# A hybrid attention and gMLP layer on 8 cores: the last w_down tile in two transfers, the final scaling and stores in column halves

## The edit

The last load of w_down is issued as two transfers, one per half of the inner layer, with a semaphore each, and `down(10)` waits for the second only ahead of r = 1. The final scaling is split by column halves of `out_row` (0 to 255 on VectorE, 256 to 511 on ScalarE). Each store takes all 128 partitions of one column half, in 128 pieces of 1 KB, where it took 64 partitions in pieces of 2 KB. Each store waits for its own half of the scaling.

```diff
+        def quarters(q):
+
+            out = t["out"]
+            return bass.AP(out.tensor, out.offset + q * 256, [[HALF, 2], [D, OWN], [1, 256]])
...
-                if (kind, i) == ("kv", 0):
+                if (kind, i) == ("d", FT - 1):
+
+                    for s in range(2):
+                        sp.dma_start(place[:, s, :], src[:, s, :]).then_inc(last_landed[s], 16)
+                elif (kind, i) == ("kv", 0):
...
-            sp.wait_ge(fin, 1)
-            sp.dma_start(t["out"][:, 0:HALF], out_row[0:OWN, :]).then_inc(out_landed, 16)
+            sp.wait_ge(fin_left, 1)
+            sp.dma_start(quarters(0), out_row[:, 0:256]).then_inc(out_landed, 16)
             sp.wait_ge(out_landed, 32)
...
-            a.wait_ge(fin, 1)
-            a.dma_start(t["out"][:, HALF:D], out_row[OWN:P, :]).then_inc(out_landed, 16)
+            a.wait_ge(rs_3_ready, 1)
+            a.wait_ge(gained, 2)
+            a.activation(out_row[:, 256:512], out_row[:, 256:512], ACT.Copy, scale=rs_3).then_inc(fin_right, 1)
+            a.wait_ge(fin_right, 1)
+            a.dma_start(quarters(1), out_row[:, 256:512]).then_inc(out_landed, 16)
...
-            dve.tensor_scalar(out_row[:, :], out_row[:, :], rs_3, None, ALU.mult).then_inc(fin, 1)
+            dve.tensor_scalar(out_row[:, 0:256], out_row[:, 0:256], rs_3, None, ALU.mult).then_inc(fin_left, 1)
...
             def down(c):
-                wait_landed(pe, "d", c)
+                if c < FT - 1:
+                    wait_landed(pe, "d", c)
                 for r in range(2):
+                    if c == FT - 1:
+                        pe.wait_ge(last_landed[r], 16)
```

More of the change, by code:

```diff
@@ L214, in hybrid_layer @@
         first_landed = sem("first_landed")
+        last_landed = [sem("last_low_landed"), sem("last_high_landed")]
         gain_landed, rel_landed, mask_landed, smalls_landed = (sem("gain_landed"), sem("rel_landed"),
@@ L251, in hybrid_layer @@
         act_turned, act_ready, half_done = sem("act_turned"), sem("act_ready"), sem("half_done")
-        gained, ss_3_ready, ss_3_done, ms_3_ready, rs_3_ready, fin = (
-            sem("gained"), sem("ss_3_ready"), sem("ss_3_done"), sem("ms_3_ready"), sem("rs_3_ready"), sem("fin"))
+        gained, ss_3_ready, ss_3_done, ms_3_ready, rs_3_ready, fin_left, fin_right = (
+            sem("gained"), sem("ss_3_ready"), sem("ss_3_done"), sem("ms_3_ready"), sem("rs_3_ready"),
+            sem("fin_left"), sem("fin_right"))
         block = ctx.enter_context(nc.Block())
```

## The computation

```python
def reference(x, ...):
    ...
    x = x + y @ w_out[l]
    h = rms_norm(x, norm_ffn[l])
    x = x + (jax.nn.silu(h @ w_gate[l]) * (h @ w_up[l])) @ w_down[l]
    return rms_norm(x, norm_final)
```

## Where the time went without the edit

| what | before |
|---|---|
| time, median of 3 runs | 172.19 us (172.04 to 172.23) |
| the profiled execution's own time | 171.88 us |
| its span on the slowest core (core 3) | 170.1 us |
| spans of the 8 cores | 168.3 to 170.1 us |
| PE busy | 154.1 us (91%) |
| ACT busy | 50.9 us (30%) |
| DVE busy | 56.2 us (33%) |
| DMA over the span | 52.15 MB, mean 307 GB/s |

### Profiler output for the unedited kernel

One profiled execution on the slowest core, in us unless ns is written; L12 is line 12 of the kernel. 1 busy time (PEld: TensorE's weight loads), 2 busy tenths in 40 slices (PEclk: granted clock), 3 DMA queues, 4 the chain that ended last, 5 costly groups with the idle time before them and its releaser, 6 DMA issues.

```text
span 170.1 us, 2291 instructions; the slowest of 8 cores (168.3 to 170.1 us)
## 1 busy us (share of the span) xinstructions
PE 154.1 (91%) x900; PEld 94.4 (55%) x900; DVE 56.2 (33%) x106; ACT 50.9 (30%) x83; POOL 36.0 (21%) x58
## 2 busy tenths in 40 slices
PE   0699999999999999997699999999999998999770
PEld 0547888888888724484496643333333335666440
DVE  3560268656685354728722230000000031000021
ACT  3551445764467262355923020000000041110020
POOL 2540067544760693000101101000000000000001
PEclk9999999999999999999755999999999999999997
DMA  5899999999899999999999999999999999999402
GB/s 141 227 332 311 336 347 309 319 271 324 289 356 356 331 327 350 358 321 354 336 336 335 355 318 336 321 343 344 347 325 364 349 341 345 339 335 306 167 3 62
DMA packets 11091, 52.15 MB, mean 307 GB/s; under 512 B 1945, under 2 KB 1990, under 8 KB 7752
## 3 DMA queue, kind: packets, MB, share of 16 engines
q1 hardware_dynamic: 10764, 51.83, 91.9%
q10 hardware_dynamic: 316, 0.17, 0.3%
HBM read 51.74 MB, written 0.26 MB: 306 GB/s over the span
## 4 chain that ended last, share of the span: by engine, by line
PE 53%; issue 37%; ACT 3%; DMA 2%; DVE 2%; POOLq 0%; POOL 0%; SPq 0%
PE ps L719 9%; PE ps L721 9%; PE ps L720 9%; PE ps L894 5%; PE ps L787 4%; PE ps L878 2%; DMA land<-in_w_in 2%; PE ps L744 2%; PE ps L940 1%; PE ps L733 1%; PE ps L750 1%; PE ps L904 1%; PE ps L819 1%; PE ps L736 1%; PE ps L852 1%
## 5 line engine op out<-in xcount | busy, mean ns | idle before, releaser
L940 PE MATMUL ps<-land,h 128*64 128x512 f32 (+1 forms) x192 | 38.2, 558 | 0.0
L940 PEld LDWEIGHTS ps<-land,h 128*64 128x64 f32 x192 | 13.6, 137 | 23.6 <-issue 23.6
L990 PE MATMUL ps<-land,bias 128*64 128x256 f32 x176 | 20.1, 382 | 2.2 <-DMA land<-in_w_down 1.5
L990 PEld LDWEIGHTS ps<-land,bias 128*64 128x64 f32 x176 | 12.2, 137 | 9.2 <-DMA land<-in_w_down 2.4
L358 POOL CAST hz<-h 128x128 fp32r<-128x128 f32 x16 | 10.2, 665 | 20.8 <-DVE h L546 20.8
L698 DVE SCALAR_TENSOR_TENSOR v<-ps,small,kT 128x512 f32<-128x512 f32 (+1 forms) x3 | 2.1, 706 | 34.0 <-PE ps L940 34.0
L719 PE MATMUL ps<-w_hi,h 128*128 128x512 f32 x32 | 13.3, 415 | 0.0
L395 POOL TENSOR_TENSOR small<-small 128x1 f32<-128x1 f32 x1 | 0.5, 549 | 60.0 <-DVE small L709 60.0
L511 ACT ACTIVATE kT<-ps,small 128x512 f32<-128x512 f32 (+1 forms) x3 | 2.0, 652 | 37.0 <-PE ps L940 37.0
L720 PE MATMUL ps<-w_lo,h 128*128 128x512 f32 x32 | 13.0, 406 | 0.0
L721 PE MATMUL ps<-w_hi,h 128*128 128x512 f32 x32 | 12.9, 405 | 0.0
(11 more groups left out here) (150 smaller groups left out, 223.8 us busy)
## 6 DMA issues: line engine op xcount, KB each, us to landing
land<-in_w_gate SPq DMA_DIRECT2D x8, 1408.0 KB, 14.8
land<-in_w_up SPq DMA_DIRECT2D x8, 1408.0 KB, 15.5
land<-in_w_down SPq DMA_DIRECT2D x11, 1024.0 KB, 24.8
land<-in_w_in SPq DMA_DIRECT2D x19, 512.0 KB, 13.7
land<-in_w_out SPq DMA_DIRECT2D x8, 512.0 KB, 18.1
land<-in_xT SPq DMA_DIRECT2D x8, 256.0 KB, 9.4
land<-in_w_in SPq DMA_DIRECT2D x2, 256.0 KB, 4.3
w_sp<-in_w_sp SPq DMA_DIRECT2D x1, 256.0 KB, 10.9
```

The source lines that it names most:

```text
L940: last = pe.matmul(ps[s * OWN:(s + 1) * OWN, bank + j, 0:n], h2[:, k % 4, k // 4, :], raw(kind, k)[:, s * HALF_FF + c0:s * HALF_FF + c0 + ...
L990: last = pe.matmul(ps[n * OWN:(n + 1) * OWN, OUT_BANK[q], 0:256], actT[:, f, s * OWN:(s + 1) * OWN], raw("d", c)[:, at:at + 256], start=Fa ...
```

## Forecast, written ahead of the run

The prediction took the kernel's end as bound by w_down's arrival, then a serial tail. Its terms, -0.55 (wait) - 0.1 (scaling) + 0.15 (stores) = -0.5 us, gave 171.7 us, range 171.3 to 172.3 us.

## Measured

Run time went up by 2.5%.

The changed kernel took 176.72 us (median of 6 runs, 176.25 to 177.47), against 172.31 us for the kernel before (6 runs, 172.04 to 172.62): the ratio is 1.0254, with a 95% interval of 1.0215 to 1.0292. It is slower by 4.4 us. Medians here are over all runs of a kernel, while the ratios with their intervals leave out runs in a slower state of the chip and need not equal the quotient of two medians; where both stand, the ratio decides.

What follows compares the result with a forecast made beforehand.

Steps and rivals of the forecast that it cites:

- the cost of the stores: Final stores: 128 pieces of 1 KB instead of 64 of 2 KB each, +0.1 to +0.3 us, taken as 0.15.
- The wait between the last two tiles: TensorE's wait for the transfer between the last two w_down tiles disappears with two transfers: -0.55 us.
- one or two late DMA engines: Last w_down tile: late engines finishing their part, followed by its signal, were read as causing the 0.55 us wait.
- The low half: Last w_down tile: its low half lands near 161.4 us, so it is there when tile 9 ends at 162.1 us.
- The high half: Last w_down tile: landed at about 162.64 us, it follows at once when the low half's work ends at 163.1 us.
- The split scaling: Tail: with 256 columns each on VectorE and ScalarE, the scaling ends about 0.1 us earlier.
- The strongest way to the other side: Stores' one microsecond stretched by two thirds and a later second load signal: gain eaten, about 172.5 us; slower by over 0.2%: 0.11.

Runs made afterwards that it cites:

- even and odd rows: Kernel before, each store's destination named as even then odd output rows (outermost dimension 2), 64 partitions and 2 KB pieces kept: 178.52 us, ratio 1.0347.

## Looking back

### Why the prediction was wrong

Forecast were 171.7 us, a range of 171.3 to 172.3 us and a 0.60 chance of faster. Measured were 176.72 us, a ratio of 1.0254 (1.0215 to 1.0292).

**The main cause, on which the prediction had no term.** Each of the two new stores at the end of the kernel runs on 2 of the 16 DMA engines. Their destination is written as 2 column halves by 64 rows by 256 columns, and its outermost dimension of 2 sets the number of engines. In the trace of the changed kernel the DMA share during the stores is 0.11 to 0.15, for almost 7 us; before it was 0.88 for about 1 us. From the issue of the left store to the end of the span it took 8.6 us in place of 3.2 us. Three sorts of run show it:
- With only the stores put back, in the changed kernel, the time was 171.90 us.
- With the same 1 KB pieces but each store cut into two of 64 rows, so that 64 is outermost, the time was 171.77 us.
- In the kernel before, with nothing changed but the order in which the stores name their rows, outermost dimension 2 gave 178.52 us and 4 gave 175.42 us. Each store then ended with 2 and with 4 packets of under 512 B, one for each engine it used, where it had 16 before; in the changed kernel it was 2. The two stores seem to have shared the same two engines, as the share of both together stays at two of 16.

**The failed step: the cost of the stores.** The prediction saw that each store would move 128 pieces of 1 KB in place of 64 of 2 KB, asked what a piece costs, and estimated 0.15 us. No row gave that figure, though it came near what the pieces cost: with 256 pieces of 1 KB on all engines it took 3.39 us from the first issue to the end, against 3.18 us before, and the kernel's time was no higher. What failed is the assumption under it, not spoken in the prediction, that both forms of store use all 16 engines. The term taken as 0.15 us measured 5.4 us. The diff showed the destination's dimensions, and the share of 0.88 in the trace of before showed how much there was to lose. By the rule of the Trainium skill ("DMA: Bandwidth & Descriptors", section "Why a DMA increments its semaphore by 16 and not by 1") the engine count would be 2, and the trace agrees with 0.11 to 0.15 of 16. An estimate from the rows of before alone: 1 us at a share of 0.88 is the work of 16 engines for 0.88 us, which two engines need 7 us for, so some 6 us would be lost. The stores' traffic took 6.7 us in the changed kernel (167.0 to 173.7 us on its slowest core, 39 GB/s in the mean) and 1.3 us before, which is the 5.4 us by which the stretch from issue to end grew. The whole kernel lost 4.4 us, as the stores were issued 1.1 us earlier on the slowest core (0.4 us of it because the last two tiles started earlier, which scatters from trace to trace).

**The wait between the last two tiles: right, and mis-sized.** The prediction took 0.55 us off, for the wait between the last two tiles of w_down. It read the wait as one or two late DMA engines, which no run tested. The low half did land in time: the 32 matmuls of both tiles ran as one block. The high half was a little late on the slowest core, core 6, where the block took 3.81 us and not 3.67 us. From its start to the first squares it was 3.29 us on core 3 of the changed kernel, against 4.06 us on core 3 before. That is 0.77 us, more than the wait, as a block of 32 also takes less than two blocks of 16 (3.67 us against 2 x 1.95 us). So the term taken as 0.55 us measured 0.77 us in that stretch. On the time the gain could not be shown: with the load split alone the kernel took 171.79 us, ratio 0.9991 (0.9958 to 1.0024).

**The split scaling: a gain that wasn't there.** The prediction expected 0.1 us, from half the columns on VectorE (half of 0.49 us) and from 0.38 us on ScalarE, read from a squares operation of the same shape that takes its input from PSUM. ScalarE took 0.51 us and VectorE 0.35 us. Before, it was 2.28 us from the second squares to the issue of the left store and 2.29 us to the right one (164.64 to 166.92 and 166.93). In the changed kernel with each store cut into two by partition halves these were 2.15 and 2.31 us (164.16 to 166.31 and 166.47). The left store gained 0.13 us, the right one nothing, and the later one counts.

**The strongest way to the other side** was named as smaller pieces that stretch the stores' one microsecond by two thirds, together with a later second signal of the split load, for 172.5 us. The pieces alone would give only 172.2 us by the prediction's own terms (-0.55 - 0.1 + 0.67 us). It looked at the right place, the stores, and at the wrong mechanism, and was 4 us short.

### What to carry to other kernels

Before you rewrite how a transfer is cut, look at the outermost dimension of its destination: with 2 or 4, and not joinable with the next, the stores here ran on that many DMA engines, and with 2 the kernel lost 4.4 us. (An outermost 2 or 4 on the source side was not tried.) For each column half, two stores of 64 rows, cut by partition halves, were nearly 5 us cheaper than one that folds the halves into a dimension of 2 (171.77 against 176.72 us). In the profile, look for a low and level DMA share (here 0.11 to 0.15) at a place where nothing else works; the chain of waits ended here with the last compute instruction, 8.5 us ahead of the end, so the slow final store did not stand in it.

### What the runs showed of the hardware that was not expected

- The number of engines followed the outermost dimension of the destination: with 2 and 4, each store had 2 and 4 packets of under 512 B. Away from the first and last window, the share was 0.10 to 0.15 with 2 and 0.18 to 0.27 with 4 (2/16 is 0.125, 4/16 is 0.25). The rate goes with it, unevenly: 29 to 49 GB/s by windows of 1 us in the changed kernel, up to 102 GB/s on 4 engines, 180 to 246 GB/s on 16.
- Two outer dimensions that describe evenly spaced rows behave as one. Named as 2 groups of 32 adjacent rows, the stores kept the packet count of the queue (316) and the time (ratio 0.9994, 0.997 to 1.0018).
- The transfers on fewer engines also took longer to issue on SyncE: 0.62 us in the changed kernel, 0.63 us with 2 and 0.66 us with 4 outermost, against 0.52 us before and 0.51 us with the 2 groups of adjacent rows. They also have a dimension more that can't be joined; the runs don't tell the two apart.
- Larger pieces did not help on 2 engines: the traffic took 7.4 us in pieces of 2 KB (even and odd rows, 168.7 to 176.1 us on the slowest core) and 6.7 us in pieces of 1 KB. The orders of rows differ too.
- The first microseconds on few engines move less than the later ones: with 4 outermost 25 GB/s from 169 to 170 us and 102 GB/s from 171 to 172 us, at shares of 0.23 and 0.27. No run told why.
